# Second attention block: raw stacked queries, the norm factor in the exponential's scale, and small work among the query tiles

**Trace summary.** How to read it: one execution, slowest core, us unless ns; L and a number is a source line. 1 busy time by engine, 2 the same in 40 slices (tenths; PEclk the granted TensorE clock), 3 DMA queues, 4 the chain that set the end, 5 groups by cost and what they waited for, 6 DMA issues and landing times.

```text
span 1178.0 us, 18361 instructions
## 1 busy us (share of the span) xinstructions
PE 1077.3 (91%) x7222; PEld 976.0 (83%) x7222; DVE 780.7 (66%) x1507; ACT 580.5 (49%) x1062; POOL 184.5 (16%) x85
## 2 busy tenths in 40 slices
PE   5996699999999997898999999999889799999976
PEld 5995489899988996577998998896668699999865
DVE  4799785656678516576657656755744677777775
ACT  5542365444555324454554544545544466646454
POOL 1781011222121000000112212211000000000200
PEclk9996789999999955699999999997879899999988
DMA  8441024555454332000445455440121245454411
GB/s 338 176 148 71 1 107 152 188 186 192 170 194 172 112 124 91 1 1 36 179 144 214 171 188 190 169 152 36 37 108 72 108 145 182 178 212 166 175 54 36
DMA packets 22837, 158.33 MB, mean 134 GB/s; under 512 B 2528, under 2 KB 2784, under 8 KB 4448
## 3 DMA queue, kind: packets, MB, share of 16 engines
q1 hardware_dynamic: 21888, 153.51, 35.7%
q10 hardware_dynamic: 864, 3.65, 0.8%
HBM read 156.10 MB, written 1.05 MB: 133 GB/s over the span
## 4 chain that ended last, share of the span: by engine, by line
PE 68%; DVE 21%; ACT 7%; issue 3%; DMA 1%; POOL 0%; DVEq 0%; ACTq 0%
PE bank L666 64%; DVE obank L1750 5%; DVE split_lo L559 4%; ACT split_hi L551 2%; PE obank L666 2%; PE bank L796 1%; ACT hidden_parts L1240 1%; DVE square_sum L1742 1%; DVE hidden_parts L1742 1%; ACT L1240 1%; DVE mlp_lo L1750 1%; DVE x L1742 1%; DVE tmp L1750 1%; DMA consts<-in_consts 1%; ACT act_parts L1243 1%
## 5 line engine op out<-in xcount | busy, mean ns | idle before, releaser
L666 PE MATMUL bank<-act_parts,split_hi 128*128 128x256 f32 (+1 forms) x1632 | 332.1, 301 | 30.6 <-DVE split_lo L559 13.0
L559 DVE TENSOR_TENSOR split_lo<-ring,split_hi 128x1024 fp32r<-128x1024 f32 (+1 forms) x206 | 265.5, 1299 | 130.7 <-ACT split_hi L551 130.3
L551 ACT ACTIVATE split_hi<-ring 128x1024 fp32r<-128x1024 f32 (+1 forms) x280 | 287.8, 1045 | 114.1 <-PE bank L666 112.8
L559 POOL TENSOR_TENSOR split_lo<-ring,split_hi 128x1024 fp32r<-128x1024 f32 (+1 forms) x74 | 181.2, 2454 | 956.4 <-ACT split_hi L551 956.4
L666 PEld LDWEIGHTS bank<-act_parts,split_hi 128*128 128x128 f32 x1632 | 267.0, 198 | 41.8 <-issue 26.3
L666 PE MATMUL bank<-hidden_parts,split_hi 128*128 128x512 f32 (+1 forms) x816 | 265.5, 377 | 4.2 <-POOL split_lo L559 3.0
L666 PE MATMUL bank<-act_parts,split_lo 128*128 128x256 f32 x880 | 254.1, 289 | 0.0
L666 PE MATMUL bank<-hidden_parts,split_lo 128*128 128x256 f32 x752 | 210.2, 280 | 0.0
L666 PEld LDWEIGHTS bank<-hidden_parts,split_hi 128*128 128x128 f32 x816 | 148.7, 188 | 35.7 <-POOL split_lo L559 3.7
L666 PEld LDWEIGHTS bank<-act_parts,split_lo 128*128 128x128 f32 x880 | 174.8, 199 | 0.0
L666 PE MATMUL bank<-mlp_hi,split_hi 128*128 128x256 f32 x512 | 146.0, 285 | 4.9 <-DVE mlp_lo L1750 2.5
(11 more groups left out here) (226 smaller groups left out, 1309.2 us busy)
## 6 DMA issues: line engine op xcount, KB each, us to landing
ring<-in_weights SPq DMA_DIRECT2D x141, 1024.0 KB, 4.8
ring<-in_weights SPq DMA_DIRECT2D x5, 768.0 KB, 4.1
x<-in_x ACTq DMA_DIRECT2D x1, 1024.0 KB, 7.7
y<-in_mem ACTq DMA_DIRECT2D x1, 1024.0 KB, 9.7
out<-x SPq DMA_DIRECT2D x4, 256.0 KB, 2.5
consts<-in_consts ACTq DMA_DIRECT2D x1, 867.5 KB, 12.6
ring<-in_weights SPq DMA_DIRECT2D x1, 512.0 KB, 3.7
consts<-in_consts ACTq DMA_DIRECT2D x1, 260.0 KB, 7.7
```

The costliest lines, as they stand in the source:

```text
L551: nc.scalar.activation(split_hi[:, w % SPLIT, 0:n], src, ACT.Copy).then_inc(sem("high_parts"), 1)
L559: (nc.vector if engine == "vector" else nc.gpsimd).tensor_tensor(split_lo[:, w % SPLIT, 0:n], src, split_hi[:, w % SPLIT, 0:n].bitcast(F32 ...
L666: return nc.tensor.matmul(dst, lhsT, rhs, start=start, stop=stop)
```

**Starting point.**

| | before |
|---|---|
| median of 3 runs | 1173.15 us (1172.31 to 1178.43) |
| span of the profiled execution | 1178.0 us |
| TensorE matmul busy | 1077.3 us, 91% |
| VectorE busy | 780.7 us, 66% |
| ScalarE busy | 580.5 us, 49% |
| GpSimd busy | 184.5 us, 16% |

**Task.**

```python
h = rms_norm(x, norm_mix_g[l])
shared = shared_nsa_kv(x, ...)        # compressed, selected and window keys and values
u = h @ b_w_in[i]                     # 768 query + 256 memory query + 36 gate columns
q = rms_norm(u[..., :NSA_W].reshape(B, S, NSA_HEADS, HEAD_DIM), b_q_norm_g[i])
qm = rms_norm(u[..., NSA_W:NSA_W + MEM_W].reshape(B, S, MEM_HEADS, HEAD_DIM), mem_q_norm_g[l])
gates = jax.nn.sigmoid(u[..., NSA_W + MEM_W:] + b_gate_b[i]).reshape(B, S, NSA_HEADS, 3)
# compress: gelu(32-token windows (2048 wide) @ w1) @ w2, for k and for v
# nsa_attention: o_cmp * g0 + o_slc * g1 + o_win * g2, three softmaxes for each of 12 heads
nsa_out = nsa_attention(q, gates, *shared)
mix = jnp.concatenate([nsa_out, memory_attention(qm, mk, mv)], axis=-1)
x = x + mix @ w_out[l]
```

**Modification.** The weights' columns are reordered, so that the two memory query tiles come first. Queries are no longer normed: ScalarE and VectorE write the high and low part of each head, times the gain, into the two halves of the partitions of one stack, and the norm factor enters as the scale of the exponential and in the maximum. The compression's matmuls are issued between those of the query tiles, the parts of the memory attention between query tiles. The gates become a split product with tokens on partitions, with a sigmoid made of exp and a reciprocal. The scores and transposes of the compressed branch move into the group attention, after its units 1 and 5; its filler matmuls (`keep_busy`) go.

```diff
-    linear("b_in", 4)
+    linear("b_in", 2)
     linear("ks.bc", 1)
...
-                    half = slice(64 * (j % 2), 64 * (j % 2) + 64)
                     both = dst[:, width * i:width * i + width].rearrange("p (b k) -> p b k", b=2)
-                    product(both, [part[half, 3 * g + j // 2, tok] for part in query_parts],
-                            [part[half, :, g, 0:u.keys] for part in (kd_hi, kd_lo)], True, False)
+                    for part in (kd_hi, kd_lo):
+                        mm(both, query_stack[:, 6 * g + j, tok], part[:, :, g, 0:u.keys], part is kd_hi, False)
...
             def group_attention():
 
                 n = len(NSA_UNITS)
-                keep_busy(take("nsa", "S", 0), 10)
+                pe.wait_ge(sem("nsa.keys"), 4)
+                pe.wait_ge(sem("nsa.queries"), 2)
                 group_scores(0)
...
+                    if w == CMP_SCORES:
+                        compressed_scores()
+                    if w == CMP_TRANSPOSED:
+                        compressed_transposed()
...
+            def linear_beside_compress(t, n, half):
+
+                dense, kts = split_tile("b_in", t)
                 pe.wait_ge(sem(f"windows_{n}"), 1)
+                w = block_ready(f"cmp_{n}", KD * half)
+                beside = take(f"cmp_{n}", 0) if half == 0 else bank(f"cmp_{n}", 0)
+                dst = take("b_in", t)
+                for k in range(kts):
                     for c in range(2):
+                        last = mm(beside[:, 32 * c:32 * c + 32], w[:, k, 128 * c:128 * c + 128],
+                                  windows[:, "kv".index(n), KD * half + k, :], half + k + c == 0, half + c == 2 and k == KD - 1)
...
+                    last = product(dst[:, 0:SEQ], [part[:, k, :] for part in dense], [part[:, k, :] for part in projected],
+                                   k == 0, k == kts - 1)
+                ready(last)
...
             pe.wait_ge(sem("queries.act"), KD)
-            linear("b_in", 0, 4, projected)
+            linear("b_in", 0, 2, projected)
             head_bcast("ks")
-            linear("b_in", 4, 4, projected)
-            compress("k", 0)
-            head_stat("bq")
-            compress("v", 1)
...
-            head_bcast("bq")
...
+            linear("b_in", 2, 1, projected)
+            for t in range(2):
+                wait_emptied(pe, "b_in", t)
+            query_heads_stat("mq", 0, 2)
+            scores("mem1", UNITS["mem1"][0], 0)
+            scores("mem1", UNITS["mem1"][1], 1)
+            linear_beside_compress(3, "k", 0)
+            memory_transposed(0)
+            linear_beside_compress(4, "k", 1)
+            memory_transposed(1)
+            memory_outputs(0)
+            scores("mem1", UNITS["mem1"][2], 2)
+            linear_beside_compress(5, "v", 0)
+            for t in (2, 3, 4):
+                wait_emptied(pe, "b_in", t)
+            query_heads_stat("qa", 2, 3)
+            memory_outputs(1)
+            memory_transposed(2)
+            scores("mem1", UNITS["mem1"][3], 3)
+            linear_beside_compress(6, "v", 1)
...
+            linear("b_in", 7, 1, projected)
+            memory_outputs(3)
...
+            def query_tile(t):
+
+                wait_tile(act, "b_in", t)
+                ps = bank("b_in", t)
+                do(sq[:, t, :], ps[:, 0:SEQ], ACT.Square)
+                for i in range(2):
+                    half = slice(64 * i, 64 * i + 64)
+                    last = copy(query_stack[0:64, 2 * (t - 2) + i, :], ps[half, 0:SEQ], const("g_bq")[half, :])
+                last.then_inc(sem("nsa.high_queries"), 1)
...
-                    last = do(probs[:, n % 3, part], ps[:, part], ACT.Exp, negmax[:, c:c + 1], accum_out=rowsum[:, c:c + 1])
+                    g, j, _ = u.heads[i]
+                    f = RC["nsa"] + 12 * u.tt + 6 * g + j
+                    last = do(probs[:, n % 3, part], ps[:, part], ACT.Exp, negmax[:, c:c + 1], rc[:, f:f + 1],
+                              accum_out=rowsum[:, c:c + 1])
...
+            def query_tile(t):
+
+                dve.wait_ge(sem("nsa.high_queries"), t - 1)
+                for i in range(2):
+                    h, half = 2 * (t - 2) + i, slice(64 * i, 64 * i + 64)
+                    stt(query_stack[64:128, h, :], bank("b_in", t)[half, 0:SEQ], const("g_bq")[half, :],
+                        query_stack[0:64, h, :].bitcast(F32), ALU.mult, ALU.subtract)\
+                        .then_inc(emptied("b_in", t) if i else sem("nsa.queries"), 1)
...
-                nc.vector.reduce_max(negmax[:, c:c + len(u.heads)], bank("nsa", "S", n)[:, :].rearrange("p (s k) -> p s k", k=u.keys),
-                                     X_AXIS, negate=True).then_inc(sem("negmax"), 1)
+                settle(nc.vector.reduce_max(rowmax[:, c:c + m], bank("nsa", "S", n)[:, :].rearrange("p (s k) -> p s k", k=u.keys),
+                                            X_AXIS))
+                f, one = first_head(u)
+                tt_(*(part[:, c:c + m].rearrange("p (h b) -> p h b", b=2) for part in (negmax, rowmax)),
+                    bcast(rc[:, RC["nsa"] + 12 * u.tt + f:RC["nsa"] + 12 * u.tt + f + one:2], 2), ALU.mult).then_inc(sem("negmax"), 1)
```

More of the change, by code:

```diff
@@ L72, in weight_blocks @@
     add("kv", KD, 768)
-    add("b_in", KD, 1024)
+    add("b_in", KD, 768)
     add("cmp_k", 16, 256)
-    add("cmp_v", 16, 256)
+    add("cmp_v", KD, 256)
+    add("b_in", KD, 256, column=768)
+    add("cmp_v", KD, 256, first=KD)
     add("gates", KD, 36)
@@ L270, in psum_tiles @@
     linear("ks.stat", 1)
-    linear("b_in", 4)
+    linear("b_in", 2)
     linear("ks.bc", 1)
[L273 to L276, removed]
+    linear("b_in", 1, 2)
+    linear("mq.stat", 1)
+    out.extend(("mem1", "S", n) for n in range(2))
+    linear("b_in", 1, 3)
+    out.append(("mem1", "T", 0))
+    linear("cmp_k", 1)
+    linear("b_in", 1, 4)
+    out.append(("mem1", "T", 1))
+    out.append(("mem1", "S", 2))
+    linear("b_in", 1, 5)
+    linear("qa.stat", 1)
+    out.append(("mem1", "T", 2))
+    out.append(("mem1", "S", 3))
+    linear("cmp_v", 1)
+    linear("b_in", 1, 6)
+    linear("kc", 1)
+    out.append(("mem1", "T", 3))
     linear("gates", 1)
-    linear("bq.bc", 4)
-    linear("kc", 1)
     linear("kc.norm", 1)
[L281 to L290, removed]
+    linear("b_in", 1, 7)
+    linear("vc", 1)
+    out.append(("nsa", "S", 0))
+    linear("qb.stat", 1)
+    out.append(("nsa", "S", 1))
     n = len(NSA_UNITS)
-    out.extend(("nsa", "S", w) for w in range(2))
     for w in range(n):
@@ L414, in build @@
             pass
-        with nc.sbuf_tensor("query_hi", [128, KD, SEQ], F32R) as query_hi:
+        with nc.sbuf_tensor("query_stack", [128, 12, SEQ], F32R) as query_stack:
             pass
@@ L464, in build @@
                 nc.sbuf_tensor("pt_lo", [128, 512 * PT_RING], F32R) as pt_lo, nc.sbuf_tensor("kd_lo", [128, 1024], F32R) as kd_lo_:
+            pass
+        with nc.sbuf_tensor("gate_weights_hi", [128, KD * 36], F32R) as gate_weights_hi, \
+                nc.sbuf_tensor("gate_weights_lo", [128, KD * 36], F32R) as gate_weights_lo:
             pass
@@ L484, in build @@
         vbd_parts = [vbd_hi, vbd_lo]
-        query_parts = [query_hi, query_lo]
+        gate_weights = [part[:, :].rearrange("p (k c) -> p k c", k=KD) for part in (gate_weights_hi, gate_weights_lo)]
         value_parts = [value_hi, value_lo]
-        gates = hid[:, 5632:5888]
         ksraw = hid[:, 6144:6656].rearrange("p (a t) -> p a t", a=2)
@@ L522, in block_done @@
             elif name in DIRECT:
-                if r:
-                    wait_tile(eng, name, 1)
+                if name == "gates":
+                    eng.wait_ge(sem("gates.low_weights"), 1)
+                elif r:
+                    wait_tile(eng, name, 0)
                 else:
@@ L590, in wait_out @@
         def wait_out(eng, name):
-            eng.wait_ge(sem("out_ready"), sum(group[0] != "nsa" and n <= OUT[name] for group, n in OUT.items()))
+            eng.wait_ge(sem("out_ready"), sum(group[0] not in ("nsa", "mem1") and n <= OUT[name] for group, n in OUT.items()))
         def out_emptied(name):
@@ L859, in attention, with query_heads_stat @@
                         outputs(kind, units[w - 2], w - 2)
+            def query_heads_stat(name, first, count):
+                dst = take(f"{name}.stat", 0)
+                for tt in range(TT):
+                    for k in range(count):
+                        c = tt * 2 * count + 2 * k
+                        last = mm(dst[:, c:c + 2], sq[:, first + k, 128 * tt:128 * tt + 128], const("headsel"))
+                ready(last)
             def group_scores(n):
@@ L890, in group_outputs @@
                 kts = burst.tt + 1
+                if burst.last:
+                    pe.wait_ge(sem("nsa.compressed_values"), 1)
+                    wait_emptied(pe, "cmp.T", 0)
+                    for j in range(3):
```

(189 more changed lines are left out.)

279 lines of the change are left out of this document (147 added, 132 removed).

**After the run.** New time over old: 0.987, so faster.

The changed kernel took 1163.62 us (median of 4 runs, 1155.33 to 1166.27) against 1175.79 us for the kernel before (4 runs, 1172.31 to 1179.10): a ratio of 0.987 with a 95% interval of 0.982 to 0.992. It is faster, by 12 us where 28 were forecast, and the time lies above the stated range (1132 to 1161 us). The ratios here leave out executions more than 1.5% longer than the fastest of the same kernel.

A forecast was written before the change was run, and what follows sets the result against it. TensorE, mostly at its lower clock, was taken to set the time where the change acts; savings of 10, 11, 9 and 5 us less 4 gave about 31, taken as 28: 1145 us, between 1132 and 1161.

The forecast's parts named there:

- the sum behind it: Changed stretch: savings of 10, 11, 9 and 5 us, less 4 us back, net about 31 us, taken as 28.
- The compressed scores and their softmax: Group attention, later part paced by VectorE: these move in and each unit gets one more small operation, 4 us back.
- The clock, forecast near 1.00 among the query tiles: Small matmuls and memory attention between dense query tiles: clock near 1.00; first stretch 32 to about 22 us, third 17.7 to about 9.
- The chain of norms, compressed keys and gates: Second stretch, 443 to 461 us: the chain goes, some 7 us of work and waits stay, saving 11 us.
- the start of the group attention: First part of group attention: filler goes, scores need two matmuls for three, clock there was 0.74; saving 5 us.
- all the terms for this part: Three stretches from 411 to 478.7 us, ahead of the group attention: savings of 10, 11 and 9 us.
- new waits: Among the query tiles: some waits on ScalarE and VectorE will appear, so 28 us taken for about 31.
- The other side: TensorE stalls between query tiles, clock 0.5, crowded VectorE stretches group attention: about 1182 us; slower by over 0.5%, chance 0.02.

**Why the prediction was only half right.**

The direction was right, and in part the place: moving the small work among the query tiles shortened what stands in front of the group attention. The size was wrong, 12 us where 28 were forecast, and the sum behind it (31 us saved between the layer's norm and the output projection) failed in four terms.

**Main cause.** In the changed stretch of the traces, the savings came out smaller than forecast and the group attention grew. From the layer's norm to the first transposes of the group attention the kernel fell from 123.9 to 104.2 us; from there to the output projection it rose from 54.8 to 70.0 us (58.7 to 69.9 in a second pair of profiles). The largest single loss is the compressed scores: 72 matmuls of 16 columns, 11.5 us at a clock of 0.50, between units of the attention, where VectorE sat idle 8.8 us for them. With 10 of 12 heads left out this part took 59.6 us. With all 72 kept but moved into the 8.1 us in which TensorE waits anyway, it took 60.7 us, the part ahead grew by 2.5 us, and the kernel took 1149.7 us. The second loss, of like size, is half clock among the query tiles: 8.9 us in the tiles alone.

**The compressed scores and their softmax, forecast at 4 us on the path.** That price was for VectorE alone, which the prediction took for the engine that paces the attention. Its own row had TensorE busier there, 26.7 of 31.0 us against 22.8 for VectorE. TensorE's small matmuls were put at nothing, and leaving 60 of the 72 out gave 10.4 us. VectorE's part was sized about right: its busy time grew from 39.3 to 48.5 us, and with the scores nearly gone, 59.6 us against 54.8 and 58.7 us before leave 1 to 5 us for it.

**The clock, forecast near 1.00 among the query tiles.** It came for the second half of the compression only. From 397 to 420 us TensorE was busy 23.0 of 23.0 us at 0.51, from 420 to 446 us the clock was 0.96. The same work of two tiles took 9.9 and 12.0 us in the first half and 6.5 and 6.5 in the second, so the low clock cost 8.9 us in the tiles (21.9 less 13.0). With three quarters of the compression's small matmuls left out the clock was 1.00 from 397 to 425 us and the front 19.3 us shorter, with the same waits ahead. So the low clock here needs these matmuls. They are not enough to bring it, as the second half has as many. The long waits are not needed: with filler matmuls in both, the same work had 0.50 and the kernel took 1165.9 us, though waits of up to 2.4 us were left. The Trainium skill says, in "TensorE: Matmul & The Clock Gate", Part 1, that "the default state is throttled, and activity releases the throttle". The trace agrees in that half clock followed the wait of 5.2 us and full clock came back while TensorE worked behind it (0.74 over 385.9 to 394.8 us). It does not agree that work holds the full clock: it fell at 397 and again at 445 us while TensorE was busy without a gap, and here the measurement decides.

**The chain of norms, compressed keys and gates, forecast to save 11 us, and the start of the group attention, forecast to save 5.** From the layer's norm to the start of the group attention (478.7 us before, 454.2 us after) the kernel fell from 114.9 to 92.3 us, 22.6 us where all the terms for this part add up to 30. A new wait of 5.2 us, for the inverse of the key norms, stands in it, behind 7.4 us of other work in VectorE's queue. From the start of the group attention to its first transposes the time grew from 9.0 to 11.9 us, although the filler (3.7 us) went: TensorE waits 8.1 us for the first probabilities. The norm factor now enters their maximum, so the end of the chain moved here and did not go. VectorE idles 1.4 us for the head statistics and 1.4 us for the gates before it takes the first maximum. The forecast kept about 3 us for new waits. Inverting the key norms ahead of the windows only turned the wait of 5.2 us into one of 7.7 us further on, and the kernel took 1166.7 us. The same page of the Trainium skill ("Architectural detail") calls VectorE strict FIFO, and this run agrees: what stood in the queue ahead of the key norm still stood there.

**The other side, as the prediction told it:** stalls among the query tiles with the clock at 0.5, and a crowded VectorE that stretches the group attention, so that the kernel comes out slower. The low clock and the longer attention both came, but the attention grew mainly by TensorE's small matmuls and not by a crowded VectorE. The whole was given 2 in 100, as a loss; its parts belonged into the sum, as smaller savings.

**What stays open.** Why the first half of the compression ran at half clock and the second, with the same mix of matmuls, at full clock. And why the kernels' times differ by more than the changed stretch: it is 4.5 and 7.1 us shorter in two pairs of profiles, the medians are 12 us apart. With 60 of the compressed scores' matmuls left out the stretch lost 10.4 us and the median 17; with the scores moved 6.9 and 14; with the key norms inverted first, filler ahead of the first transposes and those 60 matmuls left out together 8.9 and only 5. The unchanged code behind it took 625.7 to 639.6 us in the ten profiles of this study, and a longer one had a lower granted clock (the kernel before: 635.5 us at 0.94, then 625.9 us at 0.96). Second profiles of both kernels agree on it within 1.2 us, so no share of it is shown to belong to the change.

**What to carry to other kernels.**

Price small matmuls that move onto another stage at half clock and at their full length on TensorE, not only the vector work that comes with them, and put them where TensorE waits anyway: the same 72 matmuls cost some 10 us between units of the attention and 2.5 us in a wait. Interleaving small matmuls with dense ones does not by itself hold the clock. Before taking a wait away, list what else stands in the releasing engine's queue, and where the value that was waited for is used next.

**What the runs showed of the hardware that was not expected.**

- A TensorE busy all the time can be at the lower of its two clock levels for 23 us, while three of every seven of its matmul records are dense ones of 256 columns: 0.51 in the changed kernel, 0.50 over 26 us with filler in the long waits ahead. The same mix of work ran at 0.96 in the next 26 us.
- The clock can fall without a gap in TensorE's work. It did so at 397 us, among matmuls of 32 and 256 columns, and at 445 us, among matmuls of 36 columns; with the compressed scores moved into the wait, it fell 1.8 us into these matmuls of 16 columns (1.00, then 0.51).
- Matmuls of 16 columns went at one per 160 ns at half clock (11.5 us for 72) and one per 89 ns at full clock (0.27 us for three). Two of every three load a 128x128 fp32r stationary operand, each load shows 312 to 336 ns at half clock, overlapped; that the load paces them was not tried.
- One and the same code took from 626 to 640 us in different executions, at a clock of 0.96 at one end and 0.93 at the other.
